# First attention of a fused four-layer block: the no-rope scores of heads 4 to 7 as three passes on halves

## Chip, cores and metric

The kernel runs on one core of a Trainium2 chip. The metric is the device time of one launch in microseconds; a number of runs is made and their median is quoted. The trace comes from one profiled launch.

## What is computed

The reference chains two models on a sequence of 512 tokens with width 1024. The first has two layers of a three-branch mixer; the second has two layers, of which the first (i = 0 in the kernel) holds the attention that the change touches. Cut to that part:

```
q = rmsnorm(cq) @ w_q_b      # 8 heads, 128 "nope" columns and 64 "rope" columns
k = rmsnorm(ckv) @ w_kv_b    # 8 heads, 128 "nope" columns; one shared 64 wide rope key
q, k = head-wise rmsnorm over all 192 columns with gains (q_nope, q_pe, k_nope, k_pe)
scores[h] = q_nope[h] @ k_nope[h].T + rope(q_pe[h]) @ rope(k_pe).T
out[h] = softmax(scores[h] * scale) @ v[h]     # no mask, 512 x 512 for each head
```

Memory attention (4 heads over 256 memory tokens), an output projection and a feed-forward follow in each layer.

## The kernel before

Every engine runs one program written out by hand; the engines meet only through counting semaphores, so what an engine does next is fixed by the order in its program. TensorE (PE) takes nearly every product as three matmuls on fp32r halves (`three`, lines 851 to 853: high times high, high times low, low times high), 128 x 128 weights against 512 columns. A few products are done on full fp32 operands by a single call, which the trace shows as two matmul records; the plain score is one of them.

The weights stream in granules through SP's DMA queue, ScalarE (ACT) rounds them to the high half (`cast`), GpSimd (POOL) subtracts to get the low half.

Order of work around the change, in the first attention of the second model (i = 0):

1. PE computes the groups of projections named in `GROUPS[0]`: ..., kA and kB (no-rope keys of heads 0 to 3 and 4 to 7), vA, vB, qpe (rope queries of all heads), qA and qB (no-rope queries of heads 0 to 3 and 4 to 7). Each group has four tiles of 128 tokens. Nine matmuls (three granule rows by three passes) make one tile of qA or qB.
2. A finished tile is copied by ACT from PSUM to a token-major buffer (`to_token`, or `squares`, which also squares and sums it through a throwaway tile `junk`).
3. PE turns token-major blocks to feature-major with four 128 x 128 transposes (`turn`, `turn_one`, line 1425), one head at a time. The target banks are 7 and 6 in turn: the r-th turn goes to `bk[7 - r % 2]`. ACT then copies the bank with its gain to the tile that the score uses (`feature`, lines 2208 and 2210).
4. For names in the table `LOWS`, VectorE (DVE) then subtracts the rounded tile from the bank and so leaves the low half (`lows` at line 3285, `low_rope` at 3293), counted by the semaphore `feat_lo`.
5. Two turns later the same bank is written again, so PE asks first whether it has been read:

```
def ring_free(r):
    if r >= 2:
        pe.wait_ge(t["feat"].sem, t["feat"].at(r - 1))
        if done[r - 2] in dict(LOWS):
            pe.wait_ge(t["feat_lo"].sem, t["feat_lo"].at(sum(y in dict(LOWS) for y in done[:r - 1])))
```

The turns are woven into the projections by `whole(name, free, mix)`. Those of kB go between the four tiles of qA, one after each. Those of qA (two each) and of the rope queries qpe0 go between the tiles of qB.

DVE's program in that stretch is: `rope_tiles("qpe")` (rotation of the rope queries, lines 3310 to 3317), `moments("qpe")` (lines 3162 to 3184), `finish("qpe")` and `finish("qA")` (reciprocals of roots, lines 3150 and 3154), statistics of two qB tiles, two `low_rope`, the statistics of the third tile, two more `low_rope`, then the attention. POOL scales the rotated queries after the `finish` calls (`scale_tokens`, line 2630).

The attention over 8 heads goes in steps, one for 128 query rows of a head (m = 0 to 31, head m // 4). In step m, PE makes score m (lines 1616 to 1618: the plain product and then two matmuls, with the high and the low half of the shared rope key), then, one step in four, the product with the values of a head (line 1587, eight records), then the four transposes of the probabilities of step m - 3 (line 1642), then a late turn if the table `late_turns` has one for the step: qB's four heads in steps 0 to 3, the rope queries of heads 4 to 7 (qpe1) in steps 4, 5, 7 and 9 (line 1425). The score goes to banks 4 and 5 in turn, and so score m waits for the exponential of score m - 2. DVE reduces the score to its maximum (3485) and scales it (3487), ACT takes the exponential with the sum (2379), DVE the reciprocal (3505), POOL multiplies (2616). Steps that end a head also copy the turned probabilities (ACT 2371, DVE 3499). After each of its first two multiplications POOL does two of the four parts of the scaling of qpe1.

Of the kernel before, what the change touches and what calls it, by code (L numbers as in the profile page):

```python
# [16 lines left out]
F32 = mybir.dt.float32  # L17
# [5 lines left out]
P = 128  # L23
# [288 lines left out]
LATE_FEATURES = ((None, (12, 14)), ((10, 10), (18, 18)))  # L312
# [45 lines left out]
ROPE_STEPS = {4: (0, 7), 5: (1, 6), 7: (2, 7), 9: (3, 7)}  # L358
ROPE_LOWS = (0, 0, 1, 3)
LOWS = (("cq", 3), ("kpe", 1), ("ckv", 2), ("qpe0", 4), ("qpe1", 4))  # L360
# [37 lines left out]
def attention_signals(nc):  # L398
# [3 lines left out]
        turned=count_before(TURNS[0], None), feat=count_before(TURNS[0], None), feat_lo=14, var=len(ROOTS[0]) - 1,  # L402
# [60 lines left out]
def build(nc, stream, params, consts, consts2, gains, xin, memin, out, n_granules):  # L463
# [163 lines left out]
    for i in range(2):  # L627
# [5 lines left out]
        if i == 0:  # L633
# [19 lines left out]
            b["k"] = tiles_at("k", 8, hreg + 16 * KB_)  # L653
            b["q"] = tiles_at("q", 8, a2 + 20 * KB_)
            b["qpe"] = [sb(f"qpe_0_{t}", [P, T], F32R, at=at) for t, at in enumerate(
                [a2 + x * KB_ for x in (36, 38, 16, 18, 40, 44)] + [tab_at, a2 + 42 * KB_])]
            b["qp"] = sb("qp", [P, NT, T], at=r1 + 8 * KB_)
            b["ra"], b["rb"] = (sb(f"{n}_0", [P, T], at=a2 + at * KB_) for n, at in (("ra", 32), ("rb", 34)))
            b["junk"] = sb("junk", [P, NT, T], at=a2 + 36 * KB_)
# [94 lines left out]
    with block:  # L754
# [92 lines left out]
        def _(pe):  # L847
# [476 lines left out]
            def attention_block(i):  # L1324
# [161 lines left out]
                if i == 0:  # L1486
# [32 lines left out]
                    late_turns = {(1, x): ("qB", x) for x in range(4)} | {(1, y): ("qpe1", ROPE_STEPS[y][0]) for y in ROPE_STEPS}  # L1519
# [22 lines left out]
                def late(phase, step):  # L1542

                    if (phase, step) in late_turns:
# [5 lines left out]
                        if name == "qpe1":  # L1550
                            if x == 0:
                                pe.wait_ge(t["feat"].sem, t["feat"].at(len(done)))
                            else:
                                pe.wait_ge(t["feat_lo"].sem, t["feat_lo"].at(count_before(LOWS, name) + ROPE_LOWS[x]))
                            turn_one(name, x, bk[ROPE_STEPS[step][1]])
                            return
                        if i == 0 and x == 0:
                            pe.wait_ge(t["feat_lo"].sem, t["feat_lo"].at(count_before(LOWS, "qpe0") + 4))
# [8 lines left out]
            def attention(i, phases, group, turns, fill, late):  # L1567
# [23 lines left out]
                for phase, step, now, turn, values, _ in attention_order(i, phases, PE_LAP):  # L1591
# [10 lines left out]
                    if now:  # L1602
# [10 lines left out]
                        elif i == 0:  # L1613
                            if qt == 0:
                                pe.wait_ge(t["feat_lo"].sem, t["feat_lo"].at(count_before(LOWS, "qpe0") + a + 1))
                            mm(bb, b["q"][a][:, c], b["k"][a][:, :], start=True, stop=False)  # L1616
# [139 lines left out]
        def _(act):  # L1756
# [339 lines left out]
            def attention_block(i):  # L2096
# [61 lines left out]
                def squares(name, first, x):  # L2158
# [4 lines left out]
                    to = (b["junk"] if i == 0 else tok[TOK[i][name]])  # L2163
                    for y, (at, w) in enumerate(PARTS[name]):
# [58 lines left out]
                if i == 0:  # L2223
# [54 lines left out]
                    for x in range(NT):  # L2278
# [4 lines left out]
                        for a in QUERY_TURNS[x]:  # L2283
                            feature(*a)
# [1417 lines left out]
```

## Time and profile before

| | us |
|---|---|
| median of 3 runs | 2544.53 (2544.25 to 2544.66) |
| the profiled execution, device time | 2544.25 |
| its span, first to last instruction | 2542.4 |
| PE busy in the span | 2506.8 (99%) |
| POOL, ACT, DVE busy | 1396.6, 1081.7, 1014.7 |

PE's busy time counts matmuls from their first to their modelled last moment. Since they overlap, the distance between the starts of two matmuls tells their cost better than the duration in a row. The granted TensorE clock is 1.00 in the whole span, which is the upper of its two levels, 2.4 GHz.

### The profile page before, as it was taken

Reading aid. Unit: us, or ns where it says so; the run is one execution under the profiler, and the core shown is the slowest. Engines: PE = TensorE matmul, PEld = TensorE weight load, DVE = VectorE, ACT = ScalarE, POOL = GpSimd, SP = SyncE. Lnnn points to the kernel's source line nnn. Section 1 sums busy time; section 2 is a strip of 40 time slices with the busy share of each in tenths; the row PEclk is TensorE's granted clock in tenths of the full one; section 3 lists DMA queues with packets and bytes.
Section 4 is the critical chain, followed back from the end, with each engine's and each line's share of the span. In section 5 each row is a group of like instructions: output and inputs, shape, how many; then the busy total and the mean of one; then the engine's idle time right before and its main releaser. Section 6 shows DMA issues by size and latency. Waiting matters only on the chain.

```text
span 2542.4 us, 36305 instructions
## 1 busy us (share of the span) xinstructions
PE 2506.8 (99%) x12592; PEld 2021.7 (80%) x12592; DVE 1014.7 (40%) x2187; ACT 1081.7 (43%) x1835; POOL 1396.6 (55%) x1080
## 2 busy tenths in 40 slices
PE   9999999999999999999999999999999999999999
PEld 7878888887877888888866588888888747888887
DVE  6567542124576752114676522111025562211100
ACT  6337552235427453224556523333135463333321
POOL 6424755566624765557744545566456254565653
PEclk9999999999999999999999999999999999999999
DMA  5312113324212212333320122333333102233332
GB/s 194 93 49 84 51 44 99 100 84 142 83 59 75 67 43 75 100 95 121 116 75 26 34 75 91 99 93 97 100 117 107 50 26 67 92 98 99 96 94 74
DMA packets 62366, 215.11 MB, mean 85 GB/s; under 512 B 7312, under 2 KB 10512, under 8 KB 61840
## 3 DMA queue, kind: packets, MB, share of 16 engines
q1 hardware_dynamic: 62224, 213.28, 27.0%
q8 instruction: 81, 1.33, 0.2%
q14 instruction: 61, 0.50, 0.1%
HBM read 211.16 MB, written 2.10 MB: 84 GB/s over the span
## 4 chain that ended last, share of the span: by engine, by line
PE 77%; issue 11%; POOL 8%; DVE 3%; ACT 2%; DMA 0%; SPq 0%; POOLq 0%; ACTq 0%; DVEq 0%
PE bank L851 20%; PE bank L853 20%; PE bank L852 20%; POOL wl L2446 6%; PE pair L1587 2%; PE pair L851 2%; PE pair L853 2%; PE pair L852 2%; PE bank L1642 1%; PE bank L1616 1%; PE bank L1188 1%; PE pair L1425 1%; PE pair L1201 1%; PE bank L1159 1%; PE bank L1139 0%
## 5 line engine op out<-in xcount | busy, mean ns | idle before, releaser
L2446 POOL TENSOR_TENSOR wl<-raw,wh 128x512 fp32r<-128x512 f32 x750 | 1004.2, 1362 | 921.1 <-ACT wh L1824 293.7
L851 PE MATMUL bank<-hh,wh 128*128 128x512 f32 x1600 | 632.2, 395 | 0.1
L853 PE MATMUL bank<-hh,wl 128*128 128x512 f32 x1600 | 623.5, 390 | 0.0
L852 PE MATMUL bank<-hl,wh 128*128 128x512 f32 x1600 | 622.9, 389 | 0.0
L853 PEld LDWEIGHTS bank<-hh,wl 128*128 128x128 f32 x1600 | 300.3, 188 | 63.5
L851 PEld LDWEIGHTS bank<-hh,wh 128*128 128x128 f32 x1600 | 300.6, 188 | 60.7 <-issue 0.5
L852 PEld LDWEIGHTS bank<-hl,wh 128*128 128x128 f32 x1600 | 300.7, 188 | 59.9 <-issue 0.5
L2397 ACT CAST wh<-raw 128x1024 fp32r<-128x1024 f32 x120 | 125.7, 1049 | 253.9 <-PE pair L853 140.2
L1824 ACT CAST wh<-raw 128x1024 fp32r<-128x1024 f32 x104 | 109.3, 1052 | 122.1 <-PE bank L853 96.5
L851 PE MATMUL bank<-wh,hh 128*128 128x512 f32 (+2 forms) x352 | 139.6, 397 | 3.1 <-ACT vg L1843 1.6
L2078 ACT CAST wh<-raw 128x1024 fp32r<-128x1024 f32 x84 | 86.9, 1050 | 122.7 <-PE bank L853 103.3
L853 PE MATMUL bank<-wh,hl 128*128 128x512 f32 (+2 forms) x352 | 133.4, 379 | 0.0
L852 PE MATMUL bank<-wl,hh 128*128 128x512 f32 (+2 forms) x352 | 133.1, 378 | 0.0
L2616 POOL TENSOR_TENSOR P<-P,soft 128x512 f32<-128x512 f32 x64 | 66.6, 1048 | 114.5 <-DVE soft L3505 114.5
L3089 DVE TENSOR_TENSOR gs<-gs,bank 128x512 f32<-128x512 f32 x24 | 16.4, 683 | 252.4 <-PE bank L853 252.4
L2025 ACT CAST wh<-raw 128x1024 fp32r<-128x1024 f32 x72 | 75.3, 1045 | 85.0 <-PE pair L853 43.8
L3528 DVE TENSOR_TENSOR at<-row,bank 128x512 f32<-128x512 f32 x44 | 30.3, 688 | 202.2 <-PE bank L853 199.4
L851 PE MATMUL bank<-ah,wh 128*128 (+1 forms) x264 | 102.7, 389 | 0.0
L852 PE MATMUL bank<-al,wh 128*128 (+1 forms) x264 | 102.7, 389 | 0.0
L853 PE MATMUL bank<-ah,wl 128*128 (+1 forms) x264 | 102.7, 389 | 0.0
L2044 ACT ACTIVATE gs<-bank 128x512 f32<-128x512 f32 x48 | 28.8, 600 | 166.6 <-PE bank L853 166.6
L3525 DVE TENSOR_TENSOR at<-row,bank 128x512 f32<-128x512 f32 x44 | 30.3, 688 | 162.7 <-PE bank L853 162.0
(473 smaller groups left out, 4693.1 us busy)
## 6 DMA issues: line engine op xcount, KB each, us to landing
raw<-stream SPq DMA_DIRECT2D x384, 512.0 KB, 3.6
mraw<-memin SPq DMA_DIRECT2D x3, 1024.0 KB, 5.6
par<-params SPq DMA_DIRECT2D x2, 1124.5 KB, 8.8
out<-xT SPq DMA_DIRECT2D x8, 256.0 KB, 2.0
con<-consts SPq DMA_DIRECT2D x1, 1540.0 KB, 14.8
xT<-xin SPq DMA_DIRECT2D x2, 512.0 KB, 4.4
xT<-xin SPq DMA_DIRECT2D x1, 1024.0 KB, 8.3
con<-consts SPq DMA_DIRECT2D x1, 512.0 KB, 3.2
```

Of the source, the lines that this page charges most:

```text
L851: mm(o, ah, bh, start=start, stop=False)
L852: mm(o, ah, bl, start=False, stop=False)
L853: return mm(o, al, bh, start=False, stop=stop)
L1587: x = mm(bk[value_bank(i, phase, a)], vv, pts[a % 2][kb][:, :], start=(kb == 0), stop=(kb == nk - 1))
L1824: nc.scalar.copy(wh[g % SLOTS][:, :], raw[g % SLOTS][:, :]).then_inc(hi_ready, 1)
L2025: nc.scalar.copy(wh[g % SLOTS][:, :], raw[g % SLOTS][:, :]).then_inc(hi_ready, 1)
L2078: nc.scalar.copy(wh[g % SLOTS][:, :], raw[g % SLOTS][:, :]).then_inc(hi_ready, 1)
L2397: nc.scalar.copy(wh[slot][:, :], raw[slot][:, :]).then_inc(hi_ready, 1)
L2446: m = TT(wl[slot][:, c], raw[slot][:, c], wh[slot][:, c].bitcast(F32), ALU.subtract)
L2616: TT(p, p, bc(soft[:, 3, m % 4:m % 4 + 1], [P, T]), ALU.mult).then_inc(t["p"].sem, 1)
L3525: V.tensor_tensor(at_[j][:, :], row[:, :], bk[2 * j], ALU.mult).then_inc(t["f_gate"].sem, 1)
L3528: V.tensor_tensor(at_[j][:, :], row[:, :], bk[2 * j + 1], ALU.mult).then_inc(t["f_up"].sem, 1)
```

## The change

The no-rope keys and queries of heads 4 to 7 are held as fp32r tiles, a high one (written by ACT's `feature`) and a low one (written by a new DVE operation, `low_gained`) for each head, and the plain score of these heads becomes three matmuls on the halves. Heads 0 to 3 keep the fp32 product. "kB" and "qB" enter `LOWS`. DVE makes the four low key tiles right after `moments("qpe")` and ahead of `finish("qpe")`, and the four low query tiles at the ends of attention steps 0 to 3. The late turns of qB alternate between banks 7 and 6 (`LATE_STEPS`; before, all in bank 7), each waits for a count of `feat_lo`. The squares' throwaway tile shrinks to one and is reused, with a wait of ACT for its own previous copy; several tiles move to other addresses.

```diff
--- before.py
+++ after.py
@@ -309,7 +309,7 @@
     return 8 * DEPTH + 8 * m
 
 
-LATE_FEATURES = ((None, (12, 14)), ((10, 10), (18, 18)))
+LATE_FEATURES = ((None, (20, 22)), ((10, 10), (18, 18)))
 TOK = ({"mk": 0, "cq": 1, "ckv": 0, "qm": 1, "kA": 0, "kB": 2, "qpe": 1, "qA": 0, "qB": 2},
        {"mk": 0, "qm": 1, "kv": 0, "qA": 1, "qB": 0})
 PARTS = {"mk": HEAD4, "cq": ((0, 384), (384, 64)), "ckv": ((0, 256),), "qm": HEAD4, "kA": HEAD4, "kB": HEAD4,
@@ -355,9 +355,9 @@
 
 X0_TURN = 8
 QUERY_TURNS = ((("qA", 0), ("qA", 1)), (("qA", 2), ("qA", 3)), (("qpe0", 0), ("qpe0", 1)), (("qpe0", 2), ("qpe0", 3)))
-ROPE_STEPS = {4: (0, 7), 5: (1, 6), 7: (2, 7), 9: (3, 7)}
-ROPE_LOWS = (0, 0, 1, 3)
-LOWS = (("cq", 3), ("kpe", 1), ("ckv", 2), ("qpe0", 4), ("qpe1", 4))
+LATE_STEPS = {0: ("qB", 0, 7, 13), 1: ("qB", 1, 6, 14), 2: ("qB", 2, 7, 15), 3: ("qB", 3, 6, 16), 4: ("qpe1", 0, 7, 17),
+              5: ("qpe1", 1, 6, 18), 7: ("qpe1", 2, 7, 19), 9: ("qpe1", 3, 7, 21)}
+LOWS = (("cq", 3), ("kpe", 1), ("ckv", 2), ("kB", 4), ("qpe0", 4), ("qB", 4), ("qpe1", 4))
 QB_TURNS = (4, 6, 8, 9)
 CKV_TURNS = ((), (("cq", 0),), (("cq", 1),), (("cq", 2),))
 FILL_STEPS = (0, 1, 2, 3, 4, 6, 8, 10, 12, 14, 16, 18)
@@ -399,7 +399,7 @@
 
     first = dict(
         tile_done=sum(g.tiles - 1 for g in GROUPS[0].values()), evac=evac_before(0, None), roped=count_before(ROPED[0], None),
-        turned=count_before(TURNS[0], None), feat=count_before(TURNS[0], None), feat_lo=14, var=len(ROOTS[0]) - 1,
+        turned=count_before(TURNS[0], None), feat=count_before(TURNS[0], None), feat_lo=22, var=len(ROOTS[0]) - 1,
         sd=len(ROOTS[0]), rr=len(ROOTS[0]), scaled=count_before(SCALED[0], None), own=OWN2[0],
         scores=48, max=48, bias=48, exp=48, rrec=48, p=48, flipped=48, pt_a=20, pt_d=20, o=12, mix_hi=12, mix_lo=12,
         f_gate=FF, f_up=FF, f_silu=FF + 2, f_act=FF + 2, f_hi=FF, f_lo=FF + 2)
@@ -650,13 +650,15 @@
             b["qpe0_twice"] = sb("qpe0_twice", [P, 4, NT, P], at=r1 + 32 * KB_)
             b["qpe1_twice"] = sb("qpe1_twice", [P, 4, NT, P], at=r1 + 24 * KB_)
             b["v"] = tiles_at("v", 4, hreg, (P, 2 * T))
-            b["k"] = tiles_at("k", 8, hreg + 16 * KB_)
-            b["q"] = tiles_at("q", 8, a2 + 20 * KB_)
+            b["k"] = tiles_at("k", 4, hreg + 16 * KB_) + tiles_at("kBh", 4, hreg + 24 * KB_, dt=F32R)
+            b["q"] = tiles_at("q", 4, a2 + 20 * KB_) + tiles_at("qBh", 4, a2 + 28 * KB_, dt=F32R)
+            b["qBl"] = tiles_at("qBl", 4, r1 + 32 * KB_, dt=F32R)
+            b["kBl"] = tiles_at("kBl", 3, a2 + 40 * KB_, dt=F32R) + [sb("kBl_0_3", [P, T], F32R, at=tab_at + 2 * KB_)]
             b["qpe"] = [sb(f"qpe_0_{t}", [P, T], F32R, at=at) for t, at in enumerate(
-                [a2 + x * KB_ for x in (36, 38, 16, 18, 40, 44)] + [tab_at, a2 + 42 * KB_])]
+                [a2 + x * KB_ for x in (36, 38, 16, 18)] + [r1 + x * KB_ for x in (8, 10, 12, 14)])]
             b["qp"] = sb("qp", [P, NT, T], at=r1 + 8 * KB_)
             b["ra"], b["rb"] = (sb(f"{n}_0", [P, T], at=a2 + at * KB_) for n, at in (("ra", 32), ("rb", 34)))
-            b["junk"] = sb("junk", [P, NT, T], at=a2 + 36 * KB_)
+            b["junk"] = sb("junk", [P, 1, T], at=a2 + 18 * KB_)
             b["ka"], b["kb"] = (sb(f"{n}_0", [P, NT, 64], at=r1 + at * KB_) for n, at in (("ka", 16), ("kb", 17)))
             b["P"], b["PT"] = tiles_at("P", 4, a2), tiles_at("PT", 4, a2 + 8 * KB_)
         else:
@@ -1516,7 +1518,7 @@
                     whole("qpe", lambda x: taken("vB", x) if x >= 2 else None, turns("kA"))
                     whole("qA", lambda x: taken("qA", x - 2) if x >= 2 else None, turns("kB"))
                     whole("qB", evacuated("qpe"), QUERY_TURNS)
-                    late_turns = {(1, x): ("qB", x) for x in range(4)} | {(1, y): ("qpe1", ROPE_STEPS[y][0]) for y in ROPE_STEPS}
+                    late_turns = {(1, y): LATE_STEPS[y][0:2] for y in LATE_STEPS}
                 else:
                     whole("mk", down_taken(4))
                     whole("mv", down_taken(0))
@@ -1547,15 +1549,10 @@
                             tokens_ready(name)
                             if (i, phase) == (1, 1):
                                 pe.wait_ge(t["mix_lo"].sem, t["mix_lo"].at(4))
-                        if name == "qpe1":
-                            if x == 0:
-                                pe.wait_ge(t["feat"].sem, t["feat"].at(len(done)))
-                            else:
-                                pe.wait_ge(t["feat_lo"].sem, t["feat_lo"].at(count_before(LOWS, name) + ROPE_LOWS[x]))
-                            turn_one(name, x, bk[ROPE_STEPS[step][1]])
+                        if i == 0:
+                            pe.wait_ge(t["feat_lo"].sem, t["feat_lo"].at(LATE_STEPS[step][3]))
+                            turn_one(name, x, bk[LATE_STEPS[step][2]])
                             return
-                        if i == 0 and x == 0:
-                            pe.wait_ge(t["feat_lo"].sem, t["feat_lo"].at(count_before(LOWS, "qpe0") + 4))
                         pe.wait_ge(t["feat"].sem, t["feat"].at(len(done)))
                         turn_one(name, x, bk[6] if (i, phase) == (1, 1) else bk[7])
 
@@ -1612,8 +1609,12 @@
                             x = mm(bb[:, 0:N_MEM], b["qm"][a][:, c], b["mk"][a][:, :], start=True, stop=True)
                         elif i == 0:
                             if qt == 0:
-                                pe.wait_ge(t["feat_lo"].sem, t["feat_lo"].at(count_before(LOWS, "qpe0") + a + 1))
-                            mm(bb, b["q"][a][:, c], b["k"][a][:, :], start=True, stop=False)
+                                n = count_before(LOWS, ("qpe0", "qpe1")[a // 4]) + a % 4 + 1
+                                pe.wait_ge(t["feat_lo"].sem, t["feat_lo"].at(n))
+                            if a < 4:
+                                mm(bb, b["q"][a][:, c], b["k"][a][:, :], start=True, stop=False)
+                            else:
+                                three(bb, b["q"][a][:, c], b["qBl"][a - 4][:, c], b["k"][a][:, :], b["kBl"][a - 4][:, :], True, False)
                             mm(bb, b["qpe"][a][:, c], b["kpeh"][:, 0], start=False, stop=False)
                             x = mm(bb, b["qpe"][a][:, c], b["kpel"][:, 0], start=False, stop=True)
                         else:
@@ -2161,9 +2162,11 @@
                         tokens_free(name)
                     p = tile_ready(name, x)
                     to = (b["junk"] if i == 0 else tok[TOK[i][name]])
+                    if i == 0:
+                        act.wait_ge(t["evac"].sem, t["evac"].at(evac_at(i, name, x) - 1))
                     for y, (at, w) in enumerate(PARTS[name]):
                         c = first + x * len(PARTS[name]) + y
-                        m = A(to[:, x, at:at + w], p[:, at:at + w], ACT.Square, accum_out=ssq[:, c:c + 1])
+                        m = A(to[:, x if i else 0, at:at + w], p[:, at:at + w], ACT.Square, accum_out=ssq[:, c:c + 1])
                     if i == 0:
                         m = A(tok[TOK[i][name]][:, x, :], p, ACT.Copy)
                     if name == "kv":
@@ -2280,6 +2283,8 @@
                             to_token("qB", x)
                         else:
                             squares("qB", 16, x)
+                        if x == NT - 1:
+                            act.wait_ge(t["evac"].sem, t["evac"].at(evac_at(i, "qB", x)))
                         for a in QUERY_TURNS[x]:
                             feature(*a)
                     take_root("qB")
@@ -2287,10 +2292,10 @@
                     def hook(phase, step):
 
                         if step < 4:
-                            feature("qB", step, bk[7])
-                        if step - 1 in ROPE_STEPS:
-                            x, at = ROPE_STEPS[step - 1]
-                            feature("qpe1", x, bk[at])
+                            feature("qB", step, bk[LATE_STEPS[step][2]])
+                        if step > 4 and step - 1 in LATE_STEPS:
+                            name, x, at, _ = LATE_STEPS[step - 1]
+                            feature(name, x, bk[at])
                         if step in (10, 14, 18, 22):
                             cast("qA" if step < 18 else "qB", [(step - 10) // 4 % 2])
 
@@ -3293,6 +3298,13 @@
                     V.tensor_tensor(h[64:128, :], bank[64:128, :], h[64:128, :].bitcast(F32),
                                     ALU.subtract).then_inc(t["feat_lo"].sem, 1)
 
+                def low_gained(name, x, bank):
+
+                    dve.wait_ge(t["feat"].sem, t["feat"].at(count_before(TURNS[i], name) + x + 1))
+                    V.scalar_tensor_tensor(b[name + "l"][x][:, :], bank, turn_gain(i, name, x),
+                                           turn_target(i, name, x)[:, :].bitcast(F32), ALU.mult,
+                                           ALU.subtract).then_inc(t["feat_lo"].sem, 1)
+
                 def low_shared_key():
 
                     r = count_before(TURNS[i], "kpe")
@@ -3407,6 +3419,8 @@
                     attention(i, (0,), hook)
                     rope_tiles("qpe", 8, 64, b["tab"][0:2], b["qp"])
                     signal_root(moments("qpe"), "qpe")
+                    for x in range(4):
+                        low_gained("kB", x, bk[7 - (count_before(TURNS[i], "kB") + x) % 2])
                     finish("qpe")
                     finish("qA")
                     for x in range(2):
@@ -3420,9 +3434,11 @@
 
                     def hook(phase, step):
 
-                        if step - 1 in ROPE_STEPS:
-                            x, at = ROPE_STEPS[step - 1]
-                            low_rope("qpe1", x, bk[at])
+                        if step < 4:
+                            low_gained("qB", step, bk[LATE_STEPS[step][2]])
+                        if step > 4 and step - 1 in LATE_STEPS:
+                            name, x, at, _ = LATE_STEPS[step - 1]
+                            low_rope(name, x, bk[at])
                         if step == 1:
                             finish("qB")
                             own.end()
```

## Rows read from the trace of the kernel before

**Rows 1.** The page: busy time of each engine, clock in 40 slices (tenths).

```profile
PE 2506.8 (99%) x12592; PEld 2021.7 (80%) x12592; DVE 1014.7 (40%) x2187; ACT 1081.7 (43%) x1835; POOL 1396.6 (55%) x1080
PEclk9999999999999999999999999999999999999999
```

**Rows 2.** The waits of PE by releaser, whole span: us, times, longest.

```profile
PE pair L1425 <- ACT qm L2210: 1.7, 1, 1.7
```

**Rows 3.** Busy time by stage: us, busy and count of each engine, clock, DMA.

```profile
1359.20:1361.71 2.51, 2.51 (x14) 2.08 (x13) 2.44 (x35) 2.21 (x10) 0.39 (x1) 1.00 0.70 196
...
1373.96:1386.82 12.86, 9.87 (x47) 6.06 (x45) 7.34 (x32) 9.24 (x21) 6.11 (x7) 1.00 0.00 0
```

**Rows 4.** PE's timeline, turns: start, us, what, count.

```profile
1356.69 0.60 PE L1425 MATMUL pair<-con,tok 128*128 128x128 f32 x4
...
1359.20 0.60 PE L1425 MATMUL pair<-con,tok 128*128 128x128 f32 x4
...
1364.23 1.04 PE L1425 MATMUL pair<-con,tok 128*128 128x128 f32 x8
...
1370.14 1.04 PE L1425 MATMUL pair<-con,qpe_twice 128*128 128x128 f32 x8
```

**Rows 5.** DVE's timeline, end of the rope queries' moments.

```profile
1359.17 2.21 DVE L3179 BATCH_NORM_AGGREGATE mom<-stat 128x2 f32<-128x6 f32 x32
...
1361.64 0.19 DVE L3184 SCALAR_TENSOR_TENSOR rn<-mom,rn 128x32 f32<-128x32 f32 x1
1364.36 0.64 DVE L3150 RECIPROCAL rn<-sdv 128x32 f32<-128x32 f32 x2 [2.52 <-ACT sdv L2190]
```

**Rows 6.** Instructions on the tile cql: ns min/median/max, starts.

```profile
L3285 DVE SCALAR_TENSOR_TENSOR cql<-pair,gain,cqh x3: 750/751/751, 1262.3 to 1268.9; 128x512 fp32r<-128x512 f32 x3
```

**Rows 7.** ACT's timeline: last feature of kB, last squares' copy, features of qpe0.

```profile
1363.41 0.71 ACT L2210 ACTIVATE k<-pair,gain 128x512 f32<-128x512 f32 x1
...
1374.31 0.61 ACT L2168 ACTIVATE tok<-bank 128x512 f32<-128x512 f32 x1
1374.79 1.11 ACT L2208 ACTIVATE qpe<-pair 128x512 fp32r<-128x512 f32 x2
```

**Rows 8.** DVE's timeline at the attention's start.

```profile
1375.44 1.30 DVE L3293 TENSOR_TENSOR qpe<-pair,qpe 64x512 fp32r<-64x512 f32 x2 [0.19 <-ACT qpe L2208]
```

**Rows 9.** PE's timeline at the attention's start: waits of over 0.3 us.

```profile
1376.85 0.63 PE L1425 MATMUL pair<-con,tok 128*128 128x128 f32 x4 [1.39 <-DVE qpe L3293]
...
1380.49 1.12 PE L1616 MATMUL bank<-k,q 128*128 128x512 f32 x2 [1.26 <-ACT P L2379]
...
1386.82 0.66 PE L1425 MATMUL pair<-con,qpe_twice 128*128 128x128 f32 x4 [0.34 <-POOL qpe_twice L2630]
```

**Rows 10.** POOL's timeline, from the scaling of qpe0 on.

```profile
1365.11 4.05 POOL L2630 TENSOR_TENSOR qpe_twice<-qp,rn 128x512 f32<-128x512 f32 x4 [5.51 <-DVE rn L3154]
1380.71 1.04 POOL L2616 TENSOR_TENSOR P<-P,soft 128x512 f32<-128x512 f32 x1 [11.55 <-DVE soft L3505]
1381.71 2.05 POOL L2630 TENSOR_TENSOR qpe_twice<-qp,rn 128x512 f32<-128x512 f32 x2
...
1384.71 2.05 POOL L2630 TENSOR_TENSOR qpe_twice<-qp,rn 128x512 f32<-128x512 f32 x2
```

**Rows 11.** PE's timeline: score 16 (first of head 4) and its transposes.

```profile
1421.34 1.02 PE L1616 MATMUL bank<-k,q 128*128 128x512 f32 x2
...
1422.66 0.60 PE L1642 MATMUL bank<-con,P 128*128 128x128 f32 x4
1423.10 1.02 PE L1616 MATMUL bank<-k,q 128*128 128x512 f32 x2
```

**Rows 12.** All engines: score 16's maximum and exponential's sum, the load of score 18.

```profile
1422.87 0.69 DVE L3485 TENSOR_REDUCE soft<-bank 128x1 f32<-128x512 f32 x1 [0.44 <-PE bank L1618]
...
1424.52 0.19 ACT L2379 ACTIVATION_READ_ACCUMULATOR P<-bank,soft,rn 128x1 f32 x1
...
1424.76 0.30 PEld L1616 LDWEIGHTS bank<-k,q 128*128 128x128 f32 x2
```

## The prediction

> **What bounds the kernel now.** I read the page first. PE is busy for 99% of the span, the next engine for 55%, and the clock stays at its upper level from end to end [rows 1]. So the time is PE's own work plus its few waits, and an edit counts if it changes PE's work or makes PE wait. Then PE's waits, to see how long it ever stands: the longest wait is 1.7 us [rows 2]. Then the busy time by stage around the change. While PE makes the queries (kB's turns lie here) it has no free time and DVE is nearly as full, 2.44 of 2.51 us. In the attention's first steps PE is idle for 12.86 - 9.87 = 3.0 us [rows 3]. Last the timelines of each engine there, for who is early at each wait.
>
> **A. The scores, which is what the change sets out to shorten.** Score 16 and its transposes: the plain product starts at 1421.34, the transposes at 1422.66, the next score at 1423.10. A score takes 1.32 us, its transposes 0.44 [rows 11]. A pass on halves has its price from the dense stretch: from the turn at 1356.69 to that at 1359.20 lie one turn (0.44) and nine passes, so (2.51 - 0.44) / 9 = 0.23 us each [rows 4]. Two passes of the score are such passes already, so the fp32 product costs 1.32 - 0.46 = 0.86 us; three passes will cost 0.69. That is 0.17 us less for each of 16 scores: 2.7 us.
>
> Not all of it arrives. Score 18 writes the bank of score 16 and waits for its exponential. The sum of exponential 16 ends at 1424.52 + 0.19 = 1424.71, and the load of score 18 starts at 1424.76 [rows 12]. That is 0.05 us of slack, no more than a semaphore needs. The chain from the end of score 16 (DVE starts on it at 1422.87) to that load is DVE's and ACT's and gets no shorter. Between them PE does transposes, score 17, transposes, and score 17 is now 0.17 us shorter. So score 18 is held back by just that 0.17. Score 19 waits for exponential 17, which follows score 17 by the same chain, and gets no further loss. Scores 16 and 17 of a head follow the value products of a head and have slack. So up to one of the four gains is lost in every head: 16 x 0.17 = 2.7 us at best, 12 x 0.17 = 2.0 if there is no slack at all. I take 2.05, near the lower end, as the row leaves 0.05.
>
> **B. The key lows, which put a wait on PE.** With kB in `LOWS`, the turn of its third head asks for the low half of the first, as both use bank 7. DVE makes this low half only after `moments("qpe")`. Those end at 1361.64 + 0.19 = 1361.83 [rows 5], and DVE is full until then with work that the change doesn't touch [rows 3]. The new instruction is not in this trace, but one of the same form and size is: 0.75 us [rows 6]. So the low half is there at 1361.83 + 0.03 + 0.75 = 1362.6, and PE starts 0.1 us later, at 1362.7 (DVE's two instructions from 1375.44 end at 1376.74, PE follows at 1376.85 [rows 8, 9]). The turn now starts at 1359.20 [rows 4], start to start 1362.7 - 1359.2 = 3.5 us later (3.4 to 3.6). As idle time the profile will show some 0.16 less, because a row of PE begins before the one ahead of it has ended. Everything behind it in PE's queue waits too: the last tile of qA, all of qB, the attention. The work in between hides nothing, because PE has no other queue.
>
> The turn of the fourth head needs the second low half, which follows 0.75 us behind the first; a tile of qA (2.07) lies between, so it is free. The second turn of qA needs the low half of the fourth key. Its feature ends at 1363.41 + 0.71 = 1364.12 [rows 7], the low half then at 1364.92, PE could go on at 1365.0. Of the pair of turns at 1364.23 [rows 4] the second starts 0.44 later, at 1364.67. That is another 0.35 us (0.3 to 0.4).
>
> The four lows also push `finish("qpe")` back, from 1364.36 to some 1364.95 beside the shift, and with it POOL's scaling of qpe0. This ends now at 1365.11 + 4.05 = 1369.16, and PE wants it at 1370.14 [rows 4, 10]. The 0.98 us of slack cover the push of 0.55.
>
> **C. The first steps of the attention.** ACT's new wait for its own copy (1374.31 + 0.61 = 1374.92, where the next feature now starts at 1374.79 [rows 7]) delays the features by some 0.2 us. On the other hand qB's first turn needs the third rope low instead of the fourth, 0.65 us earlier (two take 1.30 [rows 8]). Net, the turn at 1376.85 comes 0.4 earlier, and so do the first exponential and the score at 1380.49 that waits for it [rows 9]. The four query lows of 0.75 us lie on DVE, where they delay maxima by at most 0.2 us each. The one that matters is in step 1, ahead of `finish("qB")`. This root releases the scaling of qpe1 on POOL, which now runs at 1381.71, straight behind a multiplication [rows 10]. Exponential 0, which lets go of PE at 1380.49, would end at 1380.0; behind it come on ACT the feature of qB's second head (0.6, as in [rows 7]), on DVE its low half (0.75) and the two small instructions of `finish`, some 0.3: 1381.7. So POOL starts at 1381.8, 0.1 late. From there POOL's chain is what it was (2.05, 1.04, 2.05) and its end releases PE's turn at 1386.82 [rows 9]. So what the double bank gives PE early is idle again before that turn: 0.1 us lost. Bounds: 0.4 gained, if POOL's chain moves with the exponentials, 0.3 lost.
>
> **The sum.** 3.5 + 0.35 + 0.1 - 2.05 = +1.9 us, against the profiled span of 2542.4 and its device time of 2544.25, which stands 0.28 under the median. All work behind the attention hangs on PE and moves with it. Predicted: 2544.53 + 1.9 = 2546.4. From the bounds (3.4 + 0.3 - 0.4 - 2.7 = +0.6; 3.6 + 0.4 + 0.3 - 2.0 = +2.3) the likeliest case's own range is 2545.1 to 2546.8.
>
> **Rivals.**
> - *The loosened waits are worth more.* PE's 3.0 idle us of the first steps [rows 3] shrink since turns no longer share one bank. For it: the waits at 1376.85 and 1380.49 both hang on the first turn. Against: POOL's release at 1386.82. If POOL gives way too, some 1.5 us come back and no score gain is lost: 3.85 - 2.7 - 1.5 = -0.35, 2544.2.
> - *The stall isn't there*, because the key lows find DVE free or PE doesn't get to the turn before them. Against: DVE's row ends at 1361.83. Then 0.35 + 0.1 - 2.05 = -1.6: 2542.9.
> - *The query lows cost PE time.* Each stands on DVE between a maximum and the next, and behind it wait the maxima, for them the exponentials, for them the scores. For it: maxima are 0.2 late by my count. If each of the four low halves costs PE 0.25 to 0.6 us: +1 to +2.4, 2547.4 to 2548.8.
> - *The clock falls, and the kernel is slower.* The place is B. The stall of 3.5 us is twice the longest wait in this trace, 1.7 us [rows 2], after which the clock stayed at the upper of its two levels [rows 1]; no row tells what a pause of 3.5 does. At the lower level, 1.2 GHz, a tile and its turn, 2.51 us [rows 4], would take 5.0. One such tile gives +1.9 + 2.5, 2548.9; two give 2551.4. It decides from 5.1 - 1.9 = 3.2 us on, about 1.3 tiles at half rate. The Trainium skill's page "TensorE: Matmul & The Clock Gate", section "Why this matters for your kernels", speaks for this rival: it warns of idle gaps between bursts of matmuls, after which TensorE is back at half rate, and the gap here is about as long as the one it warns of. No row here shows such a fall; without that rule the sum stays as it is, with it it is the one or two tiles just priced.
>
> **How the numbers follow.** The likeliest case gets 0.69. The loosened waits get 0.10, no stall 0.04, the query lows 0.09, the clock 0.06, half of it below two tiles. A place I don't see gets 0.02. A change of 0.2% (5.1 us) is about what a measurement of this kernel can tell from none. No mechanism here gives -5.1 us; faster gets 0.02. Slower holds the clock's two tiles, 0.03, and sums of the other delays with a part of it, 0.03: 0.06. Same gets the rest, 0.92. The range, 2543.8 to 2548.9, takes in the loosened waits and the query lows, and leaves out the clock and the missing stall.
>
> **What the profile of the changed kernel would show.** B: PE idle for 3.3 to 3.4 us ahead of the third kB turn, released by DVE's new line, the granted clock still 1.00 in that stretch, and 0.2 to 0.4 us ahead of the second qA turn. A: from one score of a head to the next 1.60 us in place of 1.76, except once a head, where PE's load waits for the exponential. C: idle ahead of qpe1's first turn up from 0.34 to about 0.9, by POOL. Wrong would be: no wait at that turn, a clock under 1.00, scores of heads 4 to 7 with no step of 1.60, or new waits of PE on the query lows.

## The result, and the profile after

Twenty runs of the changed kernel give a median of 2548.05 us (2545.96 to 2550.29), twenty of the kernel before 2544.60 (2543.94 to 2545.90). The ratio is 1.0013, with an interval of 1.0007 to 1.0019: 3.4 us slower, by little and clear of noise, inside the range of the prediction and within the 0.2% that it called no change. The likeliest case said 2546.4, with a range of its own of 2545.1 to 2546.8, and the median lies outside of that. Most of the missing 1.6 us have a cause, and it was among the rivals: behind the new stall TensorE's clock falls for some microseconds, in most runs.

The profiled run took 2547.74 us, its span 2545.9 us against 2542.4. The page still shows PE as the bound (busy 98%), POOL 55%, and its clock row shows tenths of nine everywhere, too coarse for what follows. The timeline of PE's turns, where [rows 4] stand for the kernel before (start, us, what; in brackets the idle time ahead and what ended it):

```profile
1357.03 0.60 PE L1427 MATMUL pair<-con,tok 128*128 128x128 f32 x4
...
1363.01 0.63 PE L1427 MATMUL pair<-con,tok 128*128 128x128 f32 x4 [3.29 <-DVE kBl L3304]
...
1365.14 0.63 PE L855 MATMUL bank<-wh,cql 128*128 128x512 f32 x1
...
1366.85 0.87 PE L1427 MATMUL pair<-con,tok 128*128 128x128 f32 x4
...
1369.64 1.22 PE L1427 MATMUL pair<-con,tok 128*128 128x128 f32 x8
...
1372.76 1.03 PE L1427 MATMUL pair<-con,tok 128*128 128x128 f32 x8
```

The second row is the stall: the third turn of kB stands until `low_gained` (line 3304) is done, 5.98 us behind the second turn, where it was 2.51. That is 3.47 us. The third row is the surprise: a matmul of 512 columns with 0.63 us, where those ahead of the stall have 0.39 or 0.40. From 1363.01 to 1369.64 the tiles and turns take 6.63 us for what took 5.03 [rows 4]. The stretches of the same kernel say why (length; busy time and count of PE, PE's loads, DVE, ACT, POOL; granted clock; DMA share and GB/s):

```profile
1359.20:1362.90 3.70, 0.52 (x3) 0.08 (x1) 3.56 (x39) 1.90 (x10) 0.76 (x1) 1.00 0.67 249
1363.00:1364.00 1.00, 0.99 (x7) 0.92 (x8) 0.52 (x1) 0.33 (x1) 0.00 (x0) 1.00 0.04 16
1364.00:1367.00 3.00, 3.00 (x9) 2.22 (x8) 0.75 (x1) 0.36 (x1) 0.00 (x0) 0.50 0.00 0
1367.00:1368.00 1.00, 1.00 (x7) 0.94 (x6) 0.00 (x0) 0.91 (x7) 0.00 (x0) 0.80 0.00 0
```

While PE stands the clock is full. It falls to the lower of its levels, 1.2 GHz, one microsecond after work has begun again, with PE fully busy, and comes back at about 1367.4. So the stall's row doesn't show its second cost; that lies in the work behind it.

The scores, over the four steps of one head (PE's timeline; the third row stands ahead of a score that waits for an exponential, the fourth ahead of the value product):

```profile
1436.40 0.60 PE L1643 MATMUL bank<-con,P 128*128 128x128 f32 x4
...
1438.00 0.60 PE L1643 MATMUL bank<-con,P 128*128 128x128 f32 x4
...
1439.60 0.60 PE L1643 MATMUL bank<-con,P 128*128 128x128 f32 x4
...
1441.37 0.60 PE L1643 MATMUL bank<-con,P 128*128 128x128 f32 x4
...
1446.40 0.60 PE L1643 MATMUL bank<-con,P 128*128 128x128 f32 x4
```

Two steps of a head are down to 1.60 us from 1.76, the third stays at 1.77, and the fourth, with the value product, is 5.03 instead of 5.19. A head takes 10.00 us. The sixteen scores lie between the transposes just ahead of score 16 and those just behind score 31. Before:

```profile
1420.90 0.60 PE L1642 MATMUL bank<-con,P 128*128 128x128 f32 x4
...
1462.82 1.47 PE L1642 MATMUL bank<-con,P 128*128 128x128 f32 x12
```

That is 41.92 us. In the changed kernel they start at 1426.39 and 1466.38, 39.99. The scores give 1.93 us.

The account, from start to start: +3.47 for the stall, +1.60 for the clock, +0.17 at the second turn of qA, -0.03 up to the attention, -0.07 in its first steps, -1.93 for the scores: +3.2. The other 0.34 of the 3.5 between the spans stand already at 1357.03, ahead of every edit. That offset belongs to a run: in the profiles below the same turn starts anywhere from 1356.2 to 1357.5, and at 1358.2 in e10, which the last section explains.

The 1.60 is what the slow work costs, not what is left of it. The second turn of qA waits for the fourth key low, and TensorE's slow work gives VectorE time: the low is done 3.2 us behind the start of the fourth kB turn with the fall and without it (e9), but TensorE comes to the turn later by 0.27 us. So the wait that costs 0.42 us without a fall costs 0.17 with it. Up to the turns behind it, at 1372.76, the fall has cost 1.3 us net. A run without it would come out at +1.9, which is the prediction's sum.

### The profile page after: what moved, and what is told of

The parts are those of the page before. It is cut to its first block, busy times and chain, and to the rows that moved or that the text cites. A ratio compares the mean times of both kernels' runs of the same rounds, so it can differ in the third digit from the quotient of the medians.

```text
span 2545.9 us, 36353 instructions
## 1 busy us (share of the span) xinstructions
PE 2507.3 (98%) x12608; PEld 2026.7 (80%) x12608; DVE 1019.8 (40%) x2195; ACT 1080.7 (42%) x1835; POOL 1396.6 (55%) x1080
## 4 chain that ended last, share of the span: by engine, by line
PE 77%; issue 10%; POOL 7%; DVE 3%; ACT 2%; DMA 0%; SPq 0%; POOLq 0%; ACTq 0%; DVEq 0%
PE bank L853 20%; PE bank L855 20%; PE bank L854 20%; POOL wl L2451 6%; PE pair L1584 2%; PE pair L853 2%; PE pair L855 2%; PE pair L854 2%; PE bank L1643 1%; PE pair L1427 1%; PE bank L1190 1%; PE pair L1203 1%; PE bank L1161 0%; PE bank L1141 0%; PE bank L1621 0%
```

## The experiments

Three batches, e1 to e4, e5 to e8, and e9 with e10, each share a chip and their runs of the kernel before (medians 2544.55, 2544.52 and 2544.42). Times are medians of 9 to 11 runs. A difference between two batches carries the difference of their chips. The edits are abridged: buffer names and bank arguments are left out, loops are written short, and e1's edit is left out where a run stands on top of it.

**e1: the key lows early.** The candidate for a cure: VectorE makes the first two key lows between the statistics, before PE asks for them.

```diff
-signal_root(moments("qpe"), "qpe")
-for x in range(4):
-    low_gained("kB", x, ...)
+for x in range(3):
+    stats("qpe", x)
+low_gained("kB", 0, ...)
+own(stats("qpe", 3))
+low_gained("kB", 1, ...)
+signal_root(second_moments("qpe", NT), "qpe")
+for x in range(2, 4):
+    low_gained("kB", x, ...)
```

> The changed kernel with one thing moved: VectorE makes the key low of head 4 after the statistics of the third rope-query tile and that of head 5 after the fourth, both ahead of the aggregation; heads 6 and 7 follow it as before. Theory (a stall of 3.5 us at the third kB turn, and a fall of the clock behind it worth 1.6 us in most runs): no wait of TensorE at that turn, granted clock 1.00 throughout, all runs close together, and what is left of the change is +0.2 (second qA turn) - 0.1 - 1.9 (scores) = -1.8 us against the kernel before, 2542.8. Rival (the clock falls for another reason, or the added VectorE work costs elsewhere): still a spread of over 2 us among the runs, or a time above 2545.

2542.72 us (2542.07 to 2543.54), ratio 0.9992 (0.9983 to 1.0001). PE's turns in its timeline:

```profile
1357.13 0.60 PE L1427 MATMUL pair<-con,tok 128*128 128x128 f32 x4
...
1359.65 0.60 PE L1427 MATMUL pair<-con,tok 128*128 128x128 f32 x4
...
1364.68 0.60 PE L1427 MATMUL pair<-con,tok 128*128 128x128 f32 x4
...
1365.50 0.63 PE L1427 MATMUL pair<-con,tok 128*128 128x128 f32 x4 [0.22 <-DVE kBl L3304]
...
1368.05 1.03 PE L1427 MATMUL pair<-con,tok 128*128 128x128 f32 x8
```

The first two rows lie 2.52 us apart, so the stall is gone, and no fall of the clock follows there. (The expectation had the clock at 1.00 throughout; this profile has a fall in the memory attention, of which the last section tells.) What is left is the second turn of qA: it waits for the fourth key low, and 1364.68 to 1368.05 is 3.37 us where the kernel before has 2.95, from 1364.23 [rows 4] to this row:

```profile
1367.18 1.03 PE L1425 MATMUL pair<-con,tok 128*128 128x128 f32 x8
```

That is +0.42 us (0.35 in the prediction, 0.2 in the expectation). The rival is out: the time is 2542.7 and the runs lie within 1.5 us.

**e2: the scores back.** Everything of the change but its point.

```diff
-three(bb, q[a][:, c], qBl[a - 4][:, c], k[a], kBl[a - 4], True, False)
+mm(bb, q[a][:, c].bitcast(F32), k[a].bitcast(F32), start=True, stop=False)
```

> The changed kernel with the plain score of heads 4 to 7 back to one fp32 product, of the high halves alone (the low halves are made and not used). It isolates the scores. Theory (a score on halves costs 0.16 us less, and one gain in four is lost behind the exponential): 12 x 0.16 = 1.9 us slower than the changed kernel, heads 4 to 7 at 10.47 us each as before, 2550.0 median and 2548.0 in the fastest runs. Rival (the full gain of 16 scores arrives): 2.6 us slower, 2550.7.

2549.85 us (2549.22 to 2552.02), 1.80 above the changed kernel (1.9 expected, 2.6 by the rival); 2.1 above its second measurement, e9, so the times alone, from different chips, don't part the two well. The trace does. The value products of two heads in turn, in PE's timeline, lie 10.48 us apart again, 0.48 more than in the changed kernel, 1.9 for four heads:

```profile
1433.14 3.59 PE L1584 MATMUL pair<-PT,v 128*128 128x512 f32 x8
...
1443.62 3.60 PE L1584 MATMUL pair<-PT,v 128*128 128x512 f32 x8
```

**e3: work in the pause.** The stall stays, PE is kept busy in it.

```diff
 r = len(done)
+if (i, name, x) == (0, "kB", 2):
+    taken("qpe", 0)
+    for _ in range(14):
+        mm(bk[0], cqh[:, 0, 0:P], cqh[:, 0, :], start=True, stop=True)
 ring_free(r)
```

> The changed kernel with 14 matmuls of 512 columns into an unused bank ahead of the third kB turn, in the time in which TensorE waits there. Nothing else changes; their result is not used. Theory (stall and clock are two costs): the turn starts when it did, 3.5 us late, but the clock stays at 1.00 in the span and every run lies near the fastest of the changed kernel, 2546.1, with a spread under 1 us. Rival (the clock is no cause, the slower runs come from the rest of the change): median stays at 2548.0 with fastest and slowest 4 us apart.

2546.47 us (2546.11 to 2547.07). All eleven runs lie within 1 us, against 4.3 us for the changed kernel, and they lie near its fastest runs. In the timeline and the stretch behind it:

```profile
1359.82 3.33 PE L1446 MATMUL bank<-cqh 128*128 128x512 f32 x14
1363.27 0.63 PE L1427 MATMUL pair<-con,tok 128*128 128x128 f32 x4
```

```profile
1363.00:1367.00 4.00, 3.89 (x22) 3.20 (x22) 1.53 (x3) 1.68 (x9) 0.00 (x0) 1.00 0.12 48
```

The turn starts 5.96 us behind the one before it (1357.31), as late as in the changed kernel, and the clock stays at 1.00 there (the fall in the memory attention is in this profile too). So the stall and the clock are two costs: by the medians 14 useless matmuls save 1.6 us. This is also the changed kernel without the fall at the stall, and its 2546.47 us are the 2546.4 of the prediction's sum.

**e4: a shorter pause.** The first two key lows go into the aggregation of the moments, after 22 of its 32 instructions.

```diff
 for x in range(j):
+    if x == 22: key_lows(range(2))
     m = V.bn_aggr(mom[:, x, :], stat2[:, x, :])
```

> The changed kernel with the key lows of heads 4 and 5 moved into the aggregation, after 22 of its 32 instructions, so that TensorE pauses 2.2 us instead of 3.3 ahead of the third kB turn. Theory A (the clock falls only behind a pause about as long as in the changed kernel): no fall in the trace, time = fastest runs of the changed kernel less 1.1 us, 2545.0, little spread. Theory B (any pause well above the 1.7 us seen before brings the clock down in some runs): a mean clock under 1.000 in some runs and times up to 2547.

2545.63 us (2544.80 to 2547.20). PE waits 2.14 us, and the profiled run has no fall. But the runs spread over 2.4 us, and four of eleven lie above 2546.3, 1.5 us over the fastest, where e1 and e3 on the same chip spread over 1.5 and 1.0. But 31 of the 33 runs of the kernel before there spread over 3.0. Theory A would have them within a microsecond of 2545.0. This speaks for theory B without showing it, as the trace holds only one of the runs.

**e5: a longer pause.** Two tiles' statistics are done twice ahead of the key lows.

```diff
 signal_root(moments("qpe"), "qpe")
+for x in range(2):
+    m = stats("qpe", x)
+own(m)
```

> The changed kernel with VectorE repeating the statistics of two rope-query tiles (16 instructions, same results) ahead of the key lows, so that TensorE pauses 5.4 us instead of 3.3 at the third kB turn. Theory: the pause adds 2.1 us to the fastest runs of the changed kernel (2546.1), and the clock falls in every run and costs 1.6 us more, since the low clock ends a fixed time after work resumes: 2549.9, spread under 1.5 us. Rival (the cost of the clock grows with the pause): above 2551.

2551.11 us (2550.15 to 2551.40), 1.2 above the theory and at the bound of its rival. The turn in PE's timeline, then the stretches:

```profile
1365.62 1.09 PE L1427 MATMUL pair<-con,tok 128*128 128x128 f32 x4 [5.43 <-DVE kBl L3304]
...
1370.32 0.60 PE L1427 MATMUL pair<-con,tok 128*128 128x128 f32 x4
```

```profile
1363.50:1365.50 2.00, 0.00 (x0) 0.00 (x0) 1.96 (x12) 0.00 (x0) 0.00 (x0) 0.50 0.13 53
1365.60:1370.00 4.40, 4.38 (x13) 3.63 (x14) 1.28 (x2) 0.69 (x1) 0.00 (x0) 0.50 0.00 0
1370.50:1375.00 4.50, 4.26 (x25) 3.51 (x24) 2.17 (x8) 4.41 (x15) 0.83 (x1) 1.00 0.00 0
```

Here the clock falls while PE still stands, at 1363.5, and stays low twice as long as in the changed kernel, 6.8 us, so all the work up to 1370.3 meets it low: the turn and tile take 4.70 us in place of 2.51, 2.2 us lost, more than the 1.6 of the changed kernel. The runs are close together, and the mean clock of all nine is under 1.000 (15 of the 31 runs of the kernel before beside them have 1.000), so it seems to happen in each. The theory was wrong in that it took the price for fixed; it depends on how long the clock stays low and on where that lies against the pause.

**e6: a longer chain behind the scores.** On top of e1, one small instruction between maximum and scaling, heads 4 to 7.

```diff
 dve.wait_ge(t["max"].sem, t["max"].at(m0 + m + 1))
+if (i, phase) == (0, 1) and a >= 4:
+    V.tensor_copy(soft[:, 0, c], soft[:, 0, c]).then_inc(link, 1)
+    dve.wait_ge(link, m - 15)
```

> The kernel with the early lows (2542.7) with one small VectorE instruction and its semaphore added between the maximum and its scaling for heads 4 to 7, some 0.2 us (a copy of the maximum onto itself). Theory (scores 18, 22, 26, 30 have no slack behind the exponential): each of the four heads gets longer by what is added, 10.00 to 10.2 us, 0.8 to 0.9 us in all, 2543.6. Rival (the missing quarter of the scores' gain has another cause, and there is slack): no change, 2542.7.

2543.98 us (2543.26 to 2544.86), 1.26 over e1. PE's transposes in head 4's steps, in e6:

```profile
1421.28 0.60 PE L1644 MATMUL bank<-con,P 128*128 128x128 f32 x4
...
1422.87 0.60 PE L1644 MATMUL bank<-con,P 128*128 128x128 f32 x4
...
1424.47 0.60 PE L1644 MATMUL bank<-con,P 128*128 128x128 f32 x4
...
1426.41 0.60 PE L1644 MATMUL bank<-con,P 128*128 128x128 f32 x4
```

and in e1, the same last two:

```profile
1424.89 0.60 PE L1643 MATMUL bank<-con,P 128*128 128x128 f32 x4
...
1426.66 0.60 PE L1643 MATMUL bank<-con,P 128*128 128x128 f32 x4
```

Only the step of score 18 grows, from 1.77 to 1.94 us, and so do its like in the other heads; the steps around it stay at 1.60. Four times 0.17 is 0.7 of the 1.26 us; the rest isn't in the trace, which is that of the fastest run (2543.26), and is under the spread of the runs. The step that doesn't shrink in the changed kernel is the one that waits for the exponential, and it has no slack.

**e7: the wait alone.** The kernel before, with one wait and none of the change.

```diff
 r = len(done)
+if (i, name, x) == (0, "kB", 2):
+    pe.wait_ge(t["var"].sem, t["var"].at(root_index(0, "qpe") + 1))
 ring_free(r)
```

> The kernel before the change with one wait added and nothing else: TensorE waits, ahead of the third kB turn, for the end of VectorE's moments of the rope queries, as the changed kernel does through its key lows (which come on top there). It isolates the stall. Theory: TensorE pauses 2.6 us, all behind it moves by 2.75 us, the fastest runs at 2547.3, and in some runs the clock falls and adds up to 1.7 us: median 2548, slowest 2549. Rival (the work behind absorbs the stall): under 2546.

2548.11 us (2546.76 to 2550.32), 3.6 above the kernel before: nothing behind absorbs the stall. The turn comes 2.69 us late (2.75 expected); the fastest runs lie 0.5 under the expected 2547.3 and the slowest 1.3 over the expected 2549. PE's turn, and the stretches around it:

```profile
1362.15 0.66 PE L1425 MATMUL pair<-con,tok 128*128 128x128 f32 x4 [2.53 <-DVE rn L3186]
```

```profile
1362.20:1363.20 1.00, 1.00 (x7) 0.92 (x8) 0.00 (x0) 0.35 (x1) 0.00 (x0) 1.00 0.70 274
1363.50:1366.50 3.00, 3.00 (x11) 2.30 (x10) 0.00 (x0) 0.49 (x5) 0.00 (x0) 0.50 0.00 0
```

A pause of 2.53 us is enough for the same fall, 1.3 us into the work behind it. One wait, by itself, costs as much as the whole change.

**e8: the late turns in one bank.** On top of e1, the query turns take bank 7 only, each behind the low of the one before.

```diff
-LATE_STEPS = {0: ("qB", 0, 7, 13), 1: ("qB", 1, 6, 14), 2: ("qB", 2, 7, 15), 3: ("qB", 3, 6, 16), 4: ("qpe1", 0, 7, 17),
+LATE_STEPS = {0: ("qB", 0, 7, 14), 1: ("qB", 1, 7, 15), 2: ("qB", 2, 7, 16), 3: ("qB", 3, 7, 17), 4: ("qpe1", 0, 7, 18),
```

> The kernel with the early lows (2542.7) with the four late turns of qB all in bank 7 and each waiting for the low of the one before (the first for the fourth rope low), as the kernel before had them. It isolates the loosened waits. Theory (what they give early is idle again before the turn that waits for GpSimd): within 0.3 us, 2542.8. Rival (they are worth their 0.4 us at the first turn, or more): 2543.2 to 2544.

2543.47 us (2542.63 to 2543.87), 0.75 over e1 and 0.73 over e10, so the expectation falls and the rival holds, as far as times from different chips can say; the trace agrees. PE's waits in the first steps (us in total, times, longest) are, in e8:

```profile
PE pair L1427 <- DVE qpe L3298: 1.6, 1, 1.6
PE bank L1615 <- ACT P L2384: 0.7, 1, 0.7
PE pair L1427 <- POOL qpe_twice L2635: 0.7, 1, 0.7
PE pair L1427 <- DVE qBl L3304: 0.3, 1, 0.3
```

In e1 the first is 1.0, the second 1.3, the third the same 0.7, and the last isn't there. POOL's wait doesn't take up the difference, since POOL's own start is late by as much: it waits for `finish("qB")`, behind the second query low. From the last turns of qpe0 to the first of qpe1 e8 takes 14.27 us, e1 13.67, the kernel before 13.73. With one bank the query lows would cost 0.5 us; the second bank pays for them.

**e9 and e10: the changed kernel and e1 once more, side by side.**

> The changed kernel as it is, beside the kernel with the early lows on one chip. Both theories of the clock expect what it gave: median 2548.0, fastest 2546.0, slowest over 2549. A median under 2547 would say that the fall of the clock belongs to one chip and not to the kernel.

> The kernel with the early lows once more, on the same chip as the changed kernel. Theory (stall and clock removed, the scores' gain kept): 2542.7, 5.3 us below the changed kernel and 1.8 below the kernel before, all runs within 1.5 us. Rival (its first result was luck of one chip): at or above 2544.5.

2547.73 us (2546.09 to 2549.60) and 2542.74 (2541.99 to 2544.00): 5.0 us apart on one chip, with no overlap. This time the profiled run of the changed kernel is its fastest, 2546.09 us, and one without a fall. Its timeline and stretch:

```profile
1362.81 0.63 PE L1427 MATMUL pair<-con,tok 128*128 128x128 f32 x4 [3.27 <-DVE kBl L3304]
...
1365.36 0.60 PE L1427 MATMUL pair<-con,tok 128*128 128x128 f32 x4
...
1367.88 0.60 PE L1427 MATMUL pair<-con,tok 128*128 128x128 f32 x4
1368.69 0.63 PE L1427 MATMUL pair<-con,tok 128*128 128x128 f32 x4 [0.21 <-DVE kBl L3304]
```

```profile
1363.00:1367.00 4.00, 4.00 (x23) 3.34 (x22) 1.07 (x2) 2.13 (x10) 0.00 (x0) 1.00 0.02 8
```

The same stall, then a tile at full clock, 2.55 us instead of 3.84, and a span of 2544.3 us against 2545.9. Of the 1.6 us between the spans 1.3 lie between the stall and the turns of qA, the fall's net price in one and the same program; 0.2 stand ahead of the stall already. The last two rows are the two turns of the first pair of qA, with the wait for the fourth key low between them, which the fall hides in part.

## Why the prediction came out as it did

That the time lies inside the stated range is luck. The range was widened for the loosened waits and the query lows, and neither moved this kernel; the clock, which did, was left out of it. That the change is none by the 0.2% is not luck: the sum without the clock was right, as e3 and the fastest runs show, and the clock adds too little. By the prediction's own list of what would be wrong one sign came, a clock under 1.00 behind the stall.

**The scores (A) were right in mechanism and size.** 2.05 us taken, 1.93 in the trace, 1.80 between e2 and the changed kernel. The quarter that is lost behind the exponential is shown by the one step of 1.77 us and by e6, where just that step moves. The row that told it was the load of score 18, 0.05 us behind the exponential's sum [rows 12].

**The stall (B) was right.** 3.5 us predicted, 3.47 measured. At the second turn of qA 0.35 was predicted; the full 0.42 us show in e1 and 0.41 in e9, and only 0.17 in the changed kernel's first profile, where the slow clock hides the rest.

**The clock was the step that failed, in its weight and its price, not in its place.** The rival named the place, gave it a chance of 0.06, and priced one tile at 2.5 us. It seems to happen in most runs: of the twenty, three lie at 2546.0 to 2546.2, where the sum without it had 2546.4, thirteen at 2547.3 to 2548.5, and four above that, up to 2550.29. The mean clock of the three is 1.000, that of sixteen of the other seventeen 0.999 or less (one, at 2547.29, has 1.000). A mean of 0.999 doesn't say where the clock fell, so the share of runs is inferred, not shown. Its price in the trace is 1.6 us on the work behind the stall and 1.3 net, since the low clock lasts only from 1364.0 to about 1367.4 and hides part of the next wait.

I argued from the longest wait of the trace, 1.7 us [rows 2], after which the clock stayed up, and called a pause twice as long unknown. Both halves were weak. One profile of that wait was no evidence: behind the same wait, untouched by any edit, the clock falls in seven of the eleven later profiles (last section). And unknown deserved about even odds. The page of the Trainium skill that was weighed, "TensorE: Matmul & The Clock Gate", section "Why this matters for your kernels", warned of gaps of this length, and the trace agrees: 0.50 of the clock behind it. e7 shows it behind 2.53 us too, which is shorter than the gap that the page's table warns of; here the measurement decides. With even odds the forecast would have been some 2547 to 2548, and the chance of slower no greater, as 1.9 + 1.6 stays under 5.1 us.

Why the last four lie higher still, two of them near 2550, isn't settled. Those two have a mean clock of 0.997, which is over 12 us at the lower level, where the profiled run has 6.8 in its two falls; e10 shows one way, a longer fall in the memory attention, worth 1.3 us.

**The attention's first steps (C) came out at -0.07 us where +0.1 was predicted**, within its bounds. My account of it was half right. PE idles for 0.70 us ahead of qpe1's first turn (0.34 before [rows 9], about 0.9 predicted), by POOL, as said:

```profile
1392.30 0.66 PE L1427 MATMUL pair<-con,qpe_twice 128*128 128x128 f32 x4 [0.70 <-POOL qpe_twice L2635]
```

But that POOL's chain makes the loosened waits worthless was wrong: e8 puts them at 0.6 us by the trace. They don't gain against the kernel before; they hide the query lows.

**The other rivals.** A missing stall is out. That the query lows cost PE time is true only without the second bank (e8). The loosened waits bring a net gain of no more than 0.07 us.

## What to carry to other kernels

A wait put on a TensorE that is otherwise full costs its own length and then perhaps the clock: price both, and if the wait can't go, put spare matmuls in it. Where a new step is cheap on its engine, what counts is its place in that engine's queue: with two of the four key lows moved from behind the statistics and their aggregation to between the statistics, 5.0 us go away, and with that the change turns from 3.4 us slower to 1.7 or 1.8 us faster by medians (the intervals of the two ratios, 0.9983 to 1.0001 and 0.9985 to 1.0003, just reach 1). Before crediting PE with a shorter product, look at the load two products on: if it starts right behind its release, as here 0.05 us behind, the chain between is the bound there. And one profile can't show that a wait leaves the clock alone.

## What the runs showed of the hardware that was not expected

The clock fell 1.0 to 1.3 us after the work had begun again, behind pauses of 3.29 us (the changed kernel, e2) and 2.53 us (e7), with PE fully busy at that moment; behind a pause of 5.43 us it fell inside the pause, from 1363.5 on, and stayed low for 4.7 us of work. The same program with the same pause had the fall in one profile and not in another, so one trace can't price it: the spread of the runs told of it first (4.3 us with the pause, 1.0 us with the pause filled, 1.5 and 2.0 us without it).

A fall stands elsewhere too, in the memory attention ahead of every edit, in seven of the eleven profiles that follow the one of before (the changed kernel, e1, e2, e3, e7, e8, e10); in that of before it doesn't. In the changed kernel it lies from 1302.6 to 1306.0. The stretch of 25 us around it, and PE's two waits there (from 15 us ahead on it has no other of over 0.15 us):

```profile
1300.00:1325.00 25.00, 23.17 (x100) 17.53 (x100) 20.14 (x89) 16.16 (x37) 8.73 (x8) 0.93 0.21 64
```

```profile
1300.48 1.23 PE L1427 MATMUL pair<-con,tok 128*128 128x128 f32 x8 [1.67 <-ACT qm L2213]
...
1302.49 1.20 PE L1609 MATMUL bank<-mk,qm 128*128 128x256 f32 x2 [0.78 <-ACT qm L2213]
```

The first is the 1.7 us of [rows 2]. All twelve profiles have both waits, five of them without a fall there, so the length of a wait alone doesn't tell whether the clock falls. That these waits bring the fall is argued from their place, not shown: no run took them out.

What this fall costs can be read. In six of the seven profiles it delays PE by up to 1.6 us and then by nothing, as PE would have waited there anyway; in the kernel before that wait is this one:

```profile
1307.25 0.70 PE L1612 MATMUL bank<-mk,qm 128*128 128x256 f32 x2 [1.20 <-ACT mP L2379]
```

From 1308.5 up to the second kB turn those profiles keep, within 0.1 us, the distance to the kernel before that they had ahead of the fall. In e10 the clock stays low for 6.8 us instead of 3.4, and 1.3 us are left:

```profile
1300.00:1325.00 25.00, 23.31 (x94) 17.75 (x95) 19.24 (x86) 15.57 (x35) 8.61 (x8) 0.86 0.22 64
```

So in this kernel a fall of the clock costs nothing where a wait behind it takes it up, and 1.3 us or more where no wait is long enough.
